# Eight units in place of four in the interleaved plain fp32 opening of a hybrid decoder layer, in all eight PSUM banks

## The diff under test

The first eight units are interleaved by block and multiplied in plain fp32, in eight banks. Each block of their weights is one transfer of 512 KB, the first two of them two transfers of 256 KB each with a semaphore of their own. The plain fifth unit and the two that came in halves are gone; splits begin with unit 8, and are placed anew. Unit 8 takes bank 3, 9 bank 4, 10 bank 0 and so on; `begin` waits for the fill five before in order, so for u1 ahead of unit 8. The products on zeros become 10 in place of 5.

```diff
@@ -69,16 +69,16 @@
 UNITS = U_D2 + DOWN
 
 
-EARLY = 4
-PLAIN = EARLY + 1
-HALVED = (PLAIN, PLAIN + 1)
+EARLY = 8
+PLAIN = EARLY
+IN_TWO = 2
 X_PIECES = ((0, 1), (1, 2), (2, 4), (4, 6), (6, 8))
 X_ON_ACT = 2
 WHOLE = (*range(PLAIN), *range(U_K, U_Q + 2), *range(U_F2, U_F2 + 4))
 PARTS = UNITS - len(WHOLE)
 RING = 16
 SPLITS = 5
-SPLIT_AFTER = {PLAIN - 1: (2,), PLAIN: (3,), PLAIN + 1: (4, 5), PLAIN + 2: (6, 7)}
+SPLIT_AFTER = {0: (1,), 3: (2,), 6: (3,), 7: (4,), PLAIN: (5,), PLAIN + 1: (6,), PLAIN + 2: (7,)}
 
 F32 = mybir.dt.float32
 F32R = mybir.dt.float32r
@@ -150,7 +150,8 @@
 
 
 def bank_of(name):
-    return BEGUN.index(name) % BANKS
+    n = BEGUN.index(name)
+    return n if n < EARLY else n % BANKS
 
 
 def split_no(u):
@@ -192,7 +193,7 @@
 SCALED = KD - 3
 MOMENT_AT = 2
 
-WARM = 5
+WARM = 10
 LN2_ROWS = slice(64, N + GB)
 
 
@@ -290,7 +291,7 @@
 
         x_in = [sem(f"x_in{i}") for i in range(len(X_PIECES))]
         k_in = [sem(f"k_in{k}") for k in range(KD)]
-        half_in = {u: sem(f"half_in{u}") for u in HALVED}
+        second_in = [sem(f"second_in{k}") for k in range(IN_TWO)]
         w_in = [sem(f"w_in{i}") for i in range(RING)]
         side_in = sem("side_in")
         x_hi_done = sem("x_hi_done")
@@ -321,8 +322,6 @@
         var_done = sem("var_done")
         std_done = sem("std_done")
         warm = sem("warm")
-        first_hi = sem("first_hi")
-        first_lo = sem("first_lo")
         g_done = sem("g_done")
         centred = sem("centred")
         rec_done = sem("rec_done")
@@ -477,13 +476,12 @@
                 for i in range(X_ON_ACT, len(X_PIECES)):
                     if X_PIECES[i][0] == k:
                         load_x(sp, i)
-                sp.dma_start(early[:, k, :], a["w_first"][k]).then_inc(k_in[k], 16)
-            sp.dma_start(raw[:, EARLY, :], a["w"][0]).then_inc(w_in[EARLY], 16)
-            for u in HALVED:
-                for i in range(2):
-                    cols = slice(i * HALF, (i + 1) * HALF)
-                    sp.dma_start(raw[:, u, cols], a["w"][u - EARLY][:, cols]).then_inc(w_in[u] if i else half_in[u], 16)
-            for u in range(HALVED[-1] + 1, UNITS):
+                if k < IN_TWO:
+                    sp.dma_start(early[:, k, 0:HALF], a["w_first"][k][:, 0:HALF]).then_inc(k_in[k], 16)
+                    sp.dma_start(early[:, k, HALF:D], a["w_first"][k][:, HALF:D]).then_inc(second_in[k], 16)
+                else:
+                    sp.dma_start(early[:, k, :], a["w_first"][k]).then_inc(k_in[k], 16)
+            for u in range(EARLY, UNITS):
                 if u >= RING:
 
                     if u - RING in WHOLE:
@@ -598,13 +596,6 @@
 
                     s.wait_ge(unit_done, unit_of(i - SPLITS) + 1)
                 s.activation(split_hi[:, i % SPLITS], raw[:, u % RING], ACT.Copy).then_inc(hi_done, 1)
-
-            def high_half(u, i):
-
-                cols = slice(i * HALF, (i + 1) * HALF)
-                s.wait_ge(w_in[u] if i else half_in[u], 16)
-                s.activation(split_hi[:, split_no(u), cols], raw[:, u, cols], ACT.Copy) \
-                    .then_inc(hi_done if i else first_hi, 1)
 
             def preload(i, func):
 
@@ -831,12 +822,11 @@
             for i, (k0, k1) in enumerate(X_PIECES):
                 s.wait_ge(x_in[i], 16)
                 s.activation(x2[:, k0:k1, 0, :], act[:, k0:k1, 0:T], ACT.Copy).then_inc(x_hi_done, 1)
+            split_unit(0)
             for u in range(UNITS):
                 if u in SPLIT_FIRST:
                     split_unit(split_no(u) + SPLITS)
                 after(u)
-                if u < EARLY:
-                    high_half(HALVED[u // 2], u % 2)
                 if u in SPLIT_AFTER:
                     for i in SPLIT_AFTER[u]:
                         split_unit(i)
@@ -863,13 +853,6 @@
                 v.wait_ge(hi_done, i + 1)
                 v.tensor_tensor(split_lo[:, i % SPLITS], raw[:, unit_of(i) % RING], split_hi[:, i % SPLITS],
                                 ALU.subtract).then_inc(lo_done, 1)
-
-            def low_halves(u, i):
-
-                cols = slice(i * HALF, (i + 1) * HALF)
-                v.wait_ge(hi_done if i else first_hi, split_no(u) + 1)
-                v.tensor_tensor(split_lo[:, split_no(u), cols], raw[:, u, cols], split_hi[:, split_no(u), cols],
-                                ALU.subtract).then_inc(lo_done if i else first_lo, 1)
 
             def add_halves(dst, name):
 
@@ -1227,12 +1210,11 @@
                 v.wait_ge(x_hi_done, i + 1)
                 v.tensor_tensor(x2[:, k0:k1, 1, :], act[:, k0:k1, 0:T], x2[:, k0:k1, 0, :], ALU.subtract) \
                     .then_inc(x_lo_done, 1)
+            split_unit(0)
             for u in range(UNITS):
                 first = u in SPLIT_FIRST and u not in (U_G + PROB_AT, U_G + PV_AT)
                 if not first:
                     after(u)
-                if u < EARLY:
-                    low_halves(HALVED[u // 2], u % 2)
                 for i in SPLIT_AFTER.get(u, ()):
                     split_unit(i)
                 for n in ROOM[u]:
@@ -1247,7 +1229,7 @@
             def begin(name):
 
                 n = BEGUN.index(name)
-                if n >= BANKS:
+                if n >= EARLY:
                     wait_emptied(pe, BEGUN[n - BANKS])
 
             def arrive(u):
@@ -1295,14 +1277,9 @@
 
             def column_unit(u, name, c0, x):
 
-                if u in HALVED:
-                    pe.wait_ge(first_lo, split_no(u) + 1)
-                else:
-                    arrive(u)
+                arrive(u)
                 n = x(0).shape[2]
                 for k in range(KD):
-                    if u in HALVED and k == KD // 2:
-                        arrive(u)
                     ins = by_columns(bank_of(name), c0, u, k, x(k), n, k == 0, k == KD - 1)
                 ins.then_inc(unit_done, 1)
 
@@ -1316,19 +1293,12 @@
                             pe.wait_ge(x_in[i], 16)
                     pe.wait_ge(k_in[k], 16)
                     for u, name in enumerate(names):
+                        if k < IN_TWO and u == EARLY // 2:
+                            pe.wait_ge(second_in[k], 16)
                         ins = pe.matmul(psum[:, bank_of(name), 0:T], early[:, k, u * P:(u + 1) * P], act[:, k, 0:T],
                                         start=k == 0, stop=k == KD - 1)
                         if k == KD - 1:
                             ins.then_inc(unit_done, 1)
-
-            def plain_unit(u, name):
-
-                begin(name)
-                arrive(u)
-                for k in range(KD):
-                    ins = pe.matmul(psum[:, bank_of(name), 0:T], raw[:, u, k * P:(k + 1) * P], act[:, k, 0:T],
-                                    start=k == 0, stop=k == KD - 1)
-                ins.then_inc(unit_done, 1)
 
             def transposes(name, tiles, done=None):
 
@@ -1354,7 +1324,6 @@
             keep_warm(prod[:, 0, 0:P], WARM)
 
             early_units(UP_NAMES[0:EARLY])
-            plain_unit(EARLY, UP_NAMES[EARLY])
             pe.wait_ge(x_lo_done, len(X_PIECES))
             for u in range(PLAIN, UP):
                 begin(UP_NAMES[u])
```

## The computation

```python
def layer_norm(x, g, b):
    xf = x.astype(jnp.float32)
    mu = jnp.mean(xf, axis=-1, keepdims=True)
    var = jnp.mean(jnp.square(xf - mu), axis=-1, keepdims=True)
    y = (xf - mu) * lax.rsqrt(var + LN_EPS) * g.astype(jnp.float32) + b.astype(jnp.float32)
    return y.astype(x.dtype)

def swiglu(x, w1, w3, w2):
    return (jax.nn.silu(x @ w1) * (x @ w3)) @ w2

def ffn_half_step(x, w1, w3, w2, g, b):
    return layer_norm(ALPHA * x + 0.5 * swiglu(x, w1, w3, w2), g, b)

# y = ffn_half_step(LN2(ALPHA*h1 + mixer(h1))), with h1 = ffn_half_step(x)
```

## Where the time went without the edit

| | before |
|---|---|
| time, median of 3 runs | 339.32 us (339.06 to 339.35) |
| the profiled execution's own time | 339.0 us |
| its span, slowest core (all cores) | 336.8 us (335.8 to 336.8) |
| TensorE (PE) busy | 329.4 us, 98% |
| VectorE (DVE) busy | 267.9 us, 80% |
| ScalarE (ACT) busy | 224.6 us, 67% |
| moved by DMA | 95.23 MB, mean 283 GB/s |
| chain that ended last | PE 96%, DMA 1%, issue 1%, DVE 1%, ACT 1% |

### One profiled run, no edit

The page is one execution under the profiler, slowest core; times in us unless marked ns, Lnnn a source line. Parts: engine busy times, 40 slices in busy tenths (PEclk is TensorE's granted clock), DMA queues, the critical chain, the costliest instruction groups (busy, mean ns, idle before and its releaser), DMA issues.

```text
span 336.8 us, 5376 instructions; the slowest of 8 cores (335.8 to 336.8 us)
## 1 busy us (share of the span) xinstructions
PE 329.4 (98%) x1984; PEld 273.9 (81%) x1984; DVE 267.9 (80%) x371; ACT 224.6 (67%) x346; POOL 43.9 (13%) x65
## 2 busy tenths in 40 slices
PE   6999999999999999999999999999999999999994
PEld 6999999999999999999956666677456665676892
DVE  1268877777777666577799998999999989998974
ACT  2168676666666654455268897986798887889731
POOL 0011110222201201055200860000000000000000
PEclk9999999999999999999999999999999999999998
DMA  6999999999999997857069999999999999999911
GB/s 164 318 339 340 303 321 340 332 326 325 309 240 351 331 287 241 231 159 232 6 204 290 320 332 350 339 305 312 347 305 339 345 331 351 286 340 337 326 24 33
DMA packets 28377, 95.23 MB, mean 283 GB/s; under 512 B 3832, under 2 KB 4888, under 8 KB 28284
## 3 DMA queue, kind: packets, MB, share of 16 engines
q1 hardware_dynamic: 27536, 92.33, 85.9%
q0 software_dynamic: 448, 2.23, 2.4%
q10 hardware_dynamic: 368, 0.33, 0.5%
HBM read 94.27 MB, written 0.61 MB: 282 GB/s over the span
## 4 chain that ended last, share of the span: by engine, by line
PE 96%; DMA 1%; issue 1%; DVE 1%; ACT 1%; ACTq 0%
PE psum L1268 26%; PE psum L1273 14%; PE psum L1274 13%; PE psum L1275 13%; PE psum L1267 12%; PE psum L1319 4%; PE psum L1265 2%; PE psum L1541 2%; PE psum L1398 2%; PE psum L1266 1%; DMA act<-in_x 1%; PE psum L1339 1%; PE psum L1286 1%; PE psum L1329 1%; PE psum L1346 0%
## 5 line engine op out<-in xcount | busy, mean ns | idle before, releaser
L864 DVE TENSOR_TENSOR split_lo<-raw,split_hi 128x1024 fp32r<-128x1024 f32 x159 | 191.4, 1231 | 38.9 <-ACT split_hi L600 38.0
L600 ACT ACTIVATE split_hi<-raw 128x1024 fp32r<-128x1024 f32 x159 | 166.4, 1055 | 36.0 <-PE psum L1275 19.7
L1268 PE MATMUL psum<-x,split_hi 128*128 128x392 f32 x273 | 82.5, 364 | 0.0
L1267 PE MATMUL psum<-x,split_lo 128*128 128x196 f32 x273 | 69.7, 255 | 0.0
L1267 PEld LDWEIGHTS psum<-x,split_lo 128*128 128x128 f32 x273 | 52.2, 191 | 0.0
L1273 PE MATMUL psum<-split_hi,x 128*68 128x512 f32 (+2 forms) x132 | 51.3, 389 | 0.2 <-ACT silu L788 0.2
L1268 PEld LDWEIGHTS psum<-x,split_hi 128*128 128x128 f32 x273 | 51.5, 188 | 0.0
L1274 PE MATMUL psum<-split_hi,x 128*68 128x512 f32 (+2 forms) x132 | 50.2, 380 | 0.0
L1275 PE MATMUL psum<-split_lo,x 128*68 128x512 f32 (+2 forms) x132 | 50.0, 379 | 0.0
L1268 PE MATMUL psum<-hid,split_hi 128*128 128x392 f32 x168 | 49.3, 362 | 0.0
L1267 PE MATMUL psum<-hid,split_lo 128*128 128x196 f32 x168 | 42.7, 254 | 0.0
(11 more groups left out here) (258 smaller groups left out, 392.1 us busy)
## 6 DMA issues: line engine op xcount, KB each, us to landing
raw<-in_w SPq DMA_DIRECT2D x168, 512.0 KB, 12.8
raw<-in_w_first SPq DMA_DIRECT2D x8, 256.0 KB, 7.6
ln_rows<-in_ln_rows POOLq DMA_DIRECT2D x1, 1088.0 KB, 15.0
raw<-in_w SPq DMA_DIRECT2D x4, 256.0 KB, 9.2
consts<-in_consts POOLq DMA_DIRECT2D x1, 657.0 KB, 9.6
act<-in_x SPq DMA_DIRECT2D x3, 198.0 KB, 7.5
grp_w<-in_grp_w POOLq DMA_DIRECT2D x1, 256.0 KB, 7.3
act<-in_x ACTq DMA_DIRECT2D x2, 99.0 KB, 5.2
```

What stands on the lines that cost most here:

```text
L600: s.activation(split_hi[:, i % SPLITS], raw[:, u % RING], ACT.Copy).then_inc(hi_done, 1)
L864: v.tensor_tensor(split_lo[:, i % SPLITS], raw[:, unit_of(i) % RING], split_hi[:, i % SPLITS], ALU.subtract).then_inc(lo_done, 1)
L1267: pe.matmul(part, lo, x[:, 0, :], start=False, stop=False)
L1268: return pe.matmul(both, hi, x, start=False, stop=last)
```

## A guess before measuring

TensorE was taken to bound the opening, its delays carrying to the end: late blocks end about 27.4 us, about 1 us of bank idle puts unit 8 near 28.4, 0.7 us later than before, hence 340.0 us, range 338.9 to 340.9.

## Measured

Run time went up by 0.53%.

The changed kernel took 341.53 us (median of 6 runs, 340.83 to 341.64) against 339.34 us (339.06 to 340.56): a ratio of 1.0053, 95% interval 1.0042 to 1.0064, so 0.4 to 0.6% slower. Beside later runs on another chip it was 341.60 against 339.68 us, 1.0052 (1.0036 to 1.0069). The point forecast of 340.0 us had the sign right but about a third of the size, and the time lies above the stated range.

What follows compares the result with a forecast made beforehand.

Steps and rivals of the forecast that it cites:

- The point forecast of 340.0 us: Whole kernel: 340.0 us predicted; slower by over 0.2% given 0.45, within 0.2% 0.37, faster by over 0.2% 0.18.
- the stated range: Whole kernel: the predicted time was to lie between 338.9 and 340.9 us.
- TensorE bounds the opening and a delay there carries whole to the end: Opening up to unit 8: TensorE bounds it, the chain that ended last being 96% PE, and delays carry to the end.
- Eight plain units cost 1 us more than five plain and three split: First eight units: 64 plain products at 0.33 take 21.1 us, against about 20 before, 1 us more.
- Unit 8 waits about 1 us for its bank: Before unit 8: emptying bank 3 takes 3.3 us, TensorE has 2.3 us of products left and idles about 1 us.
- Ten zeros close the gap before the first data and win most of the 2.5 us that half pace cost: Start: early products at TensorE's 1.2 GHz level cost about 2.5 us; ten zeros win most back but end at about 5.5.
- At 317 GB/s block 2 lands near 11.6 us, and six blocks behind it end at about 27.4: First weights: blocks 0 and 1 are 1 MB, not 0.5; block 2 lands near 11.6 us, six blocks of 2.64 end about 27.4.
- the forecast 28.4: Start of unit 8: near 28.4 us, 0.7 us later than the 27.73 before.
- The slowest core of before stands for the chip: All terms: unit 8's start was compared with 27.73 us before, on the chain that ended last; no size given.
- The outcome named for the other side: Opening: blocks land earlier and the evacuation chain hides, unit 8 begins at 26.5, kernel 338.1 us; faster by over 0.2% given 0.18.

## Afterwards

### Why the prediction missed the size

**The main cause of the slowdown** is a new wait of TensorE on every core before unit 8. The split of unit 9 stands in ScalarE's and VectorE's order ahead of the products that empty the bank that unit 8 needs. The profile lists 0.9 us of idle for it; from the last block's first product to unit 8 it cost 1.19 us on each of the eight cores, and with that split moved behind, and nothing else changed, the mean span of the cores fell by 1.16 us, of 1.90 lost. The second cause is waits for the weights of the first blocks, which are now twice as large: with these waits taken away alone (products reading only blocks 0 and 1) the mean span fell by 0.76 us, and with both edits by 1.97. Not all of the 0.76 is new, since the kernel before also waited for data. What the change did to each term, in the profiled executions:

| term, mean of the eight cores, us | before | after | difference |
|---|---|---|---|
| first product with data begins | 4.46 | 5.54 | +1.1 |
| the eight units at full pace (5 plain and 3 split, or 8 plain) | 20.3 | 21.1 | +0.8 |
| wait before unit 8 for its bank | 0 | 1.2 | +1.2 |
| gaps for data between the products, as the timelines list them | 0.3 | 0.8 | +0.5 |
| rest, for the most part half-pace products | 2.2 | 0.6 | -1.6 |
| unit 8 begins | 27.24 | 29.21 | +2.0 |

The first two rows are read from the timelines (20.3 is 32 products at 0.333, 2.52 for the fifth unit and 7.12 for three split ones); the rest is what remains to the measured start. Half-pace records number 86 on the eight cores before and 6 after; each follows its predecessor after 0.327 us in place of 0.165, which makes 1.7 and 0.1 us a core. So the zeros did end the half pace, and the later start, the dearer products and the longer gaps took that back; the bank wait came on top. Of the later start, about half belongs to the zeros: with five of them in the changed kernel the first product began at 5.00 us in the mean of its profiled execution.

Step by step:

- *TensorE bounds the opening and a delay there carries whole to the end.* Right: 309.1 us from unit 8's start to the end on the slowest core, before and after.
- *Eight plain units cost 1 us more than five plain and three split.* Right: 21.1 against 20.3 us, 0.8 more. A plain 128x128 by 196 product takes 0.33 us and a unit of eight 2.65; a split unit takes 2.33.
- *Unit 8 waits about 1 us for its bank.* Right in mechanism, a little short in size: 0.9 us of listed idle and 1.19 us of delay on all cores, gone once the split was moved.
- *Ten zeros close the gap before the first data and win most of the 2.5 us that half pace cost.* The half pace went, as the table shows, but its price was taken from one core and the gain was counted whole. That core had 2.1 us of half-pace records, the mean of the eight 1.7, and its first data came at 5.13 us, the latest of all. Elsewhere they came from 3.94 on, while ten zeros run until 5.0 to 5.8, so that part of the gain is start time lost, and another part went into longer waits for the blocks. Ten zeros instead of five gave the kernel before 0.25 us of mean span, and taking five from the changed kernel cost 0.33.
- *At 317 GB/s block 2 lands near 11.6 us, and six blocks behind it end at about 27.4.* This step failed, and with it the forecast of the time. 317 GB/s is the rate between 8 and 12 us. Between 2 and 8 us the cores of the changed kernel got 180 to 248 GB/s. Block 2's products began at 12.2 us in the mean, and on the slowest core block 1, not block 2, began at 10.99 and block 2 at 13.72: seven blocks were left at 11 us, not six. That is 2.1 of the 2.3 us by which unit 8 came later there than the forecast 28.4. The Trainium skill says in "HBM Reference", section "Specifications (TRN2)", that the two cores of a domain share its bandwidth. The trace agrees as far as it goes: the slow cores 0, 2, 5 and 6 are one of each pair 0-1, 2-3, 4-5 and 6-7, with 180 to 189 GB/s against 227 to 248 for its neighbour. That the lower rate is what makes these cores late fits two profiled executions of the changed kernel; no run evened the rates.
- *The slowest core of before stands for the chip.* Never said, but assumed in all terms. For core 7, the slowest of before, the forecast was unit 8 at 28.4 us, and it came at 28.34; that is in part luck, as core 7 was the faster one of its pair in this execution. The time is that of the slowest core, and this was another one, at 30.69. The starts of unit 8 spread over 1.1 us before and 2.7 us after, while between 2 and 8 us the cores got 209 to 250 GB/s before and 180 to 248 after. I take it that blocks of half the size, multiplied at half pace, left the kernel before more slack against late data; that is argued, not tested.

The outcome named for the other side, that the blocks land early and the wait for the bank hides (338.1 us), did not come true on any core: even the earliest unit 8 after, 27.98, is later than the latest before, 27.73.

### What to carry to other kernels

Where cores start together and the first transfers gate the work, read the start on every core, not on one: the metric is the slowest, and with twice the bytes per step the starts of unit 8 spread over 2.7 us here in place of 1.1. Take the delivery from the stretch in which the bytes are to come: here the steady rate of 317 GB/s stood against 180 to 248 in the first 8 us. When more fills are begun at once, follow the chain that empties the first bank that is needed again, in each engine's program order, and let nothing stand in it that has time: here the place of one split was worth 1.16 us of the 1.90. A listed gap can be less than the delay that it causes, since records overlap (0.9 against 1.19 us). And products on zeros are paid for in start time on every core whose data would have come earlier.

### What was not expected of the hardware

In the first 8 us the two cores of a pair (0-1, 2-3, 4-5, 6-7) did not get the same. In the profiled execution of the changed kernel the slower one got 181, 180, 184 and 189 GB/s and the faster 248, 227, 248 and 230; in the second one of the same kernel 168, 169, 184 and 176 against 222, 238, 228 and 238, with core 3 in place of core 2 as the slow one of its pair. Which of the two it is can change from run to run, and the slow ones end 0.8 to 2.0 us later than their neighbours. In the kernel before, all cores lay between 209 and 250 GB/s, and two of a pair at most 34 apart. Why the pairs are less even after the change was not tested.

Whether products on zeros secure the pace of what follows could be seen on the zeros themselves. Six profiled executions have ten of them: two of the changed kernel, one of the kernel before with ten, and one each of the three edits of the changed kernel that keep ten; that is 46 cores. A zero's record is 421 ns long at half pace and 275 ns at full pace. On 26 cores the last one took 404 ns or less, so the pace had begun to rise, and the zeros ended before 5.75 us: not one product behind ran at half pace, through gaps of up to 1.5 us. Core 2 of the changed kernel is one, its twenty zero records took 4.19 us, and behind gaps of 1.12 and 1.05 us its products stayed at 329 ns. On the other 20 the zeros ran at half pace to their end at 5.76 or 5.77 us (4.63 or 4.64 us for the twenty records). On 17 of these 20 the first products were at half pace: 2 to 5 records where they followed at once, but 11 or 12 where 0.5 to 0.8 us passed between the last zero and the first data. Core 7 of the kernel whose products read only blocks 0 and 1 is of this kind. The profile's granted clock reads 1.00 for both, so the pace has to be read from the records: 534 ns long and 0.327 us apart, against 328 ns and 0.165 us, that is 1.2 against 2.4 GHz.
